# A decoder layer on eight cores: three tiles against two, half a period apart, with a stored bf16 copy of the weights

**Profiler page.** One profiled execution on the slowest core, in us unless ns is written; L12 is line 12 of the kernel. 1 busy time (PEld: TensorE's weight loads), 2 busy tenths in 40 slices (PEclk: granted clock), 3 DMA queues, 4 the chain that ended last, 5 costly groups with the idle time before them and its releaser, 6 DMA issues.

```text
span 2120.4 us, 41692 instructions; the slowest of 8 cores (2099.6 to 2120.4 us)
## 1 busy us (share of the span) xinstructions
PE 1878.8 (89%) x14744; PEld 1213.5 (57%) x14744; DVE 885.6 (42%) x1989; ACT 1054.1 (50%) x2001; POOL 220.9 (10%) x421
## 2 busy tenths in 40 slices
PE   6999898769989989988859999999998985999996
PEld 3555565545657756757646556655655654655663
DVE  2220466774342052155774342033116668445213
ACT  2322468885633231246786641242234988765122
POOL 1110111100111110001110000000110110000100
PEclk9999999879989989989979999999998997999998
DMA  9698557634499899657864454566653765424541
GB/s 184 109 185 131 85 90 128 119 61 80 97 171 169 150 174 178 119 89 118 143 111 80 112 88 76 94 130 120 119 97 53 119 112 101 77 44 80 100 70 68
DMA packets 78072, 234.91 MB, mean 111 GB/s; under 512 B 8080, under 2 KB 25360, under 8 KB 77456
## 3 DMA queue, kind: packets, MB, share of 16 engines
q0 software_dynamic: 60048, 208.53, 58.6%
q1 hardware_dynamic: 17824, 23.71, 3.8%
HBM read 428.78 MB, written 13.38 MB: 209 GB/s over the span
## 4 chain that ended last, share of the span: by engine, by line
PE 67%; DVE 13%; ACT 8%; issue 6%; DMA 5%; DVEq 1%; POOL 0%; ACTq 0%; SPq 0%; POOLq 0%
PE ps L553 55%; PE ps L722 5%; PE ps L659 2%; ACT L855 2%; DMA ring<-wgu 2%; PE ps L575 2%; DVE x_b L1137 2%; DVE yg_b L1135 1%; DVE yg_a L1118 1%; DMA ring<-taps 1%; PE ps L568 1%; PE ps L647 1%; PE ps L636 1%; DVE TX_b L1265 1%; PE ps L562 1%
## 5 line engine op out<-in xcount | busy, mean ns | idle before, releaser
L553 PE MATMUL ps<-yg_a,ring 128*128 128x384 bf16 x2976 | 526.0, 335 | 20.7 <-ACT TX_b L926 11.0
L553 PE MATMUL ps<-yg_b,ring 128*128 128x384 bf16 (+1 forms) x2976 | 456.6, 310 | 7.7 <-ACT TX_a L926 7.6
L553 PEld LDWEIGHTS ps<-yg_a,ring 128*128 128x128 bf16 x2976 | 296.4, 100 | 226.6 <-issue 48.9
L553 PEld LDWEIGHTS ps<-yg_b,ring 128*128 128x128 bf16 x2976 | 291.0, 98 | 152.5 <-issue 12.4
L553 PE MATMUL ps<-big_a,ring 128*128 128x384 bf16 x1248 | 215.8, 327 | 4.6 <-DMA ring<-wd 2.5
L855 ACT ACT_TABLE_LOAD x167 | 214.3, 1283 | 4.1 <-PEq L310 1.1
L553 PE MATMUL ps<-big_b,ring 128*128 128x384 bf16 (+2 forms) x1504 | 202.4, 286 | 7.0 <-DMA ring<-kTs 2.9
L1147 DVE TENSOR_TENSOR big_b<-Cp_b,ps 128x384 bf16<-128x384 f32 (+1 forms) x132 | 67.3, 510 | 311.4 <-PE ps L553 303.0
L907 ACT ACTIVATE Cp_a<-ps 128x384 f32<-128x384 f32 x132 | 64.9, 492 | 249.4 <-PE ps L553 236.4
L1147 DVE TENSOR_TENSOR big_a<-Cp_a,ps 128x384 bf16<-128x384 f32 x132 | 72.6, 553 | 246.7 <-PE ps L553 245.8
L553 PEld LDWEIGHTS ps<-big_a,ring 128*128 128x128 bf16 x1248 | 121.6, 98 | 84.5 <-issue 7.6
(11 more groups left out here) (265 smaller groups left out, 2427.3 us busy)
## 6 DMA issues: line engine op xcount, KB each, us to landing
ring<-wgu POOLq DMA_DIRECT2D x132, 512.0 KB, 9.8
ring<-wd POOLq DMA_DIRECT2D x66, 512.0 KB, 6.6
ring<-win POOLq DMA_DIRECT2D x48, 512.0 KB, 9.5
ring<-taps POOLq DMA_DIRECT2D x48, 512.0 KB, 8.4
ring<-wout POOLq DMA_DIRECT2D x24, 512.0 KB, 10.2
ring<-kTs POOLq DMA_DIRECT2D x16, 512.0 KB, 9.0
ring<-vs POOLq DMA_DIRECT2D x16, 512.0 KB, 11.3
ring<-taps POOLq DMA_DIRECT2D x24, 256.0 KB, 7.4
```

What stands on the lines that cost most here:

```text
L553: ins = pe.matmul(out, l, m, start=(k == 0), stop=(k == n - 1))
```

**Timings so far.**

| what | us |
|---|---|
| median of three runs | 2116.65 (2114.12 to 2365.04) |
| profiled execution, slowest core (7): span | 2120.4 |
| TensorE (PE) busy, of it | 1878.8 (89%) |
| VectorE (DVE) busy | 885.6 (42%) |
| ScalarE (ACT) busy | 1054.1 (50%) |
| of it 167 table loads | 214.3 |
| mean granted TensorE clock of core 7 | 0.940 |

**Reference program.**

```python
def decoder_layer(x, conv4_buf, lru_h0, conv31_buf, mem_k, mem_v, p):
    x = x + FFN_RES * rmsnorm(swiglu(rmsnorm(x, p['g_ff1_pre']), p['ff1_w_gate'], p['ff1_w_up'], p['ff1_w_down']), p['g_ff1_post'])
    mix, new_conv4, new_h, new_conv31 = token_mixer(rmsnorm(x, p['g_mix_pre']), conv4_buf, lru_h0, conv31_buf, p)
    x = x + rmsnorm(mix, p['g_mix_post'])
    x = x + rmsnorm(memory_attention(rmsnorm(x, p['g_mem_pre']), mem_k, mem_v, p['w_q'], p['w_o']), p['g_mem_post'])
    x = x + FFN_RES * rmsnorm(swiglu(rmsnorm(x, p['g_ff2_pre']), p['ff2_w_gate'], p['ff2_w_up'], p['ff2_w_down']), p['g_ff2_post'])
    return x, new_conv4, new_h, new_conv31

def swiglu(x, w_gate, w_up, w_down):
    return (jax.nn.silu(x @ w_gate) * (x @ w_up)) @ w_down

def token_mixer(h, conv4_buf, lru_h0, conv31_buf, p):
    z_x, z_g, z_v, z_gate = jnp.split(h @ p['w_in'], [D_LRU, 2 * D_LRU, 2 * D_LRU + D_CONV], axis=-1)
    xc, new_conv4 = causal_dwconv(z_x, conv4_buf, p['lru_conv_w'], p['lru_conv_b'])          # 4 taps
    lru, new_h = rg_lru(xc, lru_h0, ...)                    # gates, then h[t] = a[t] h[t-1] + u[t]
    y_lru = jax.nn.gelu(z_g) * lru
    c, new_conv31 = causal_dwconv(z_v * jax.nn.sigmoid(z_gate), conv31_buf, ...)             # 31 taps
    y_conf = jax.nn.silu(layernorm(c, p['conf_ln_g'], p['conf_ln_b']))
    return jnp.concatenate([y_lru, y_conf], axis=-1) @ p['w_out'], new_conv4, new_h, new_conv31
```

**Change tried.** The three passes over two sets become five tiles: a has 460, 460 and 456 prompt tokens, b 336 and 336 (with the 128 sample tokens beside one of them at each stage). The order of work is rewritten so that one set is in the mixer while the other is in feed-forward; only the first feed-forward (f0 of a's and b's first tiles) still shares its slabs, and all other tiles load their own. The mixer's temporaries exist once and not once for each set. The slabs of a's first tile are written by the SyncE queue to an internal bf16 tensor in HBM, and later tiles load from there. A buffer of the ring is free again only when its store is done too. PSUM is split: feed-forward rotates through two banks, everything else through four. In feed-forward silu(g) is made as g (1 + tanh(g / 2)), with the factor 1/2 moved into the gain behind it: ScalarE's tanh and one more VectorE operation for each of the 22 blocks. Results leave from another buffer, in four parts. The strings of letters, the sums over squares and the functions of the mixer are otherwise the same work under new names.

```diff
-W = 384
+W = 464
 J = W // 4
-NRING = 12
-NROT = 6
+NRING = 11
+FFN_BANKS = (0, 1)
+MIX_BANKS = (2, 3, 4, 5)
+TILES = [("a", 0), ("b", 0), ("a", 1), ("b", 1), ("a", 2)]
+PROMPT = {"a": [460, 460, 456], "b": [336, 336]}
+T0 = {"a": [0, 796, 1592], "b": [460, 1256]}
+TOGETHER = (("f0", "gu"), ("f0", "wd"))
...
+class Slabs:
+    def __init__(self, arrived):
+        self.arrived, self.order, self.number, self.free = arrived, [], {}, {}
+    def begin(self):
+        self.order, self.number = [], {}
+    def wait(self, engine, n):
+        engine.wait_ge(self.arrived[n % NRING].sem, 16 * (n // NRING + 1))
+    def use(self, pe, key):
+        if key not in self.number:
+            n = self.number[key] = len(self.order)
+            self.order.append(key)
+            self.wait(pe, n)
+        return self.number[key] % NRING
+    def done(self, pe, keys, sig, *event):
+        for key in keys:
+            self.free[self.number[key]] = (sig, event)
+class Banks:
+    def __init__(self):
+        self.of = {}
+        self.begin()
+    def begin(self):
+        self.turn, self.gone = {}, {}
+    def take(self, pe, name, pool, sig, *event):
+        n = self.turn.get(pool, 0)
+        self.turn[pool] = n + 1
+        b = pool[n % len(pool)]
+        if b in self.gone:
+            pe.wait_ge(*self.gone[b][0](*self.gone[b][1]))
+        self.gone[b] = (sig, event)
+        self.of[name] = b
+        return b
...
+def back_of(k):
+    return TILES[k][1], TILES[k][0]
+def tile_before(sid, si):
+    k = TILES.index((sid, si)) - 1
+    return back_of(k) if k >= 0 else None
+def ago(sid, si, c, n):
+    q = 8 * TILES.index((sid, si)) + c - n
+    return back_of(q // 8) + (q % 8,) if q >= 0 else None
+def held(sid, si, tag, kind, i):
+    if (sid, si) == TILES[1] and (tag, kind) in TOGETHER:
+        return TILES[0] + (tag, kind, i)
+    return (sid, si, tag, kind, i)
 def in_turn(engine, **streams):
...
+    for g in streams.values():
+        next(g, None)
+    for k in TURNS[engine]:
+        next(streams[k], None)
+    for k, g in streams.items():
+        assert next(g, "end") == "end", (engine, k)
...
+    cast_d = nc.dram_tensor("cast", [len(KINDS), 128, 2048], BF16, kind="Internal").ap()
...
+        TX = sb("TX", [128, 8, W], F32)
+        csum = sb("csum", [128, W], F32)
+        qsum = sb("qsum", [128, W], F32)
+        xcb = sb("xcb", [128, W], BF16)
+        Gp = [sb("Gp%d" % i, [128, 4, J], BF16) for i in range(2)]
+        Y = [sb("Y%d" % i, [128, 4, 8 + J], BF16) for i in range(2)]
+        Zx = [sb("Zx%d" % i, [128, 3 + W], BF16) for i in range(2)]
...
-            g.TX = sb("TX_" + sid, [128, 8, W], F32)
...
+                    sv = slab(*held(sid, si, tag, "gu", j))[:, :].rearrange("p (s k f) -> p s k f", s=2, k=8)
+                    if (sid, si, tag, j) == ("b", 0, "f0", 0):
+                        pe.wait_ge(*act_mem("v", 1, 1))
+                    b = bank(("gate", si, tag, sid, j), FFN_BANKS, dve_ffn, "silu2", si, tag, sid, j)
                     h_group(si, tag, g, b[:, :n], sv[:, 0], n, j == 0).then_inc(*pe_ffn.up("gate", si, tag, sid, j))
-                    b = bank(("up", si, tag, sid, j), dve_ffn, "mul", si, tag, sid, j)
+                    yield
+                    b = bank(("up", si, tag, sid, j), FFN_BANKS, dve_ffn, "mul", si, tag, sid, j)
                     h_group(si, tag, g, b[:, :n], sv[:, 1], n, False).then_inc(*pe_ffn.up("up", si, tag, sid, j))
...
+                    yield
+                    tables(GELU, SILU, EXPTANH)
                     act.wait_ge(*pe_ffn("gate", si, tag, sid, j))
                     if j >= 2:
                         act.wait_ge(*dve_ffn("mul", si, tag, sid, j - 2))
-                    act.activation(out=g.Cp[j % 2][:, :n], in_=ps[bank_of["gate", si, tag, sid, j]][:, :n], func=AF.Silu).then_inc(
-                        *act_ffn.up("silu", si, tag, sid, j))
+                    act.activation(out=g.Cp[j % 2][:, :n], in_=ps[bank_of["gate", si, tag, sid, j]][:, :n], func=AF.Tanh, scale=0.5).then_inc(
+                        *act_ffn.up("tanh", si, tag, sid, j))
                 li = 0 if tag == "f0" else 1
...
+                    dve.wait_ge(*act_ffn("tanh", si, tag, sid, j))
+                    dve.scalar_tensor_tensor(out=g.Cp[j % 2][:, :n], in0=g.Cp[j % 2][:, :n], scalar=1.0, in1=ps[bank_of["gate", si, tag, sid, j]][:, :n],
+                                             op0=ALU.add, op1=ALU.mult).then_inc(*dve_ffn.up("silu2", si, tag, sid, j))
+                    dve.wait_ge(*dve_ffn("silu2", si, tag, sid, j))
+                    yield
                     dve.wait_ge(*pe_ffn("up", si, tag, sid, j))
                     dve.tensor_tensor(out=g.big[:, j, :n], in0=g.Cp[j % 2][:, :n], in1=ps[bank_of["up", si, tag, sid, j]][:, :n], op=ALU.mult).then_inc(
                         *dve_ffn.up("mul", si, tag, sid, j))
...
                 if n >= NRING:
-                    pool.wait_ge(*slab_free[n - NRING])
-                pool.dma_start(out=ring[n % NRING][:, :src.shape[1]], in_=src).then_inc(slab_in[n % NRING].sem, 16)
-                if key[0] == S_IN and key[2] == "tp" and key[4] == 0:
+                    sig, event = slabs.free[n - NRING]
+                    pool.wait_ge(*sig(*event))
+                    if written_back(slabs.order[n - NRING]):
+                        pool.wait_ge(*slab_out[n % NRING](slabs.order[n - NRING][2:]))
+                if cast_before(key):
+                    first = slabs.number[TILES[0] + key[2:]]
+                    pool.wait_ge(*slab_out[first % NRING](key[2:]))
+                    src = cast_d[PLACE[key[2:]]][:, :wide]
...
+            def write_back():
+                for n, key in enumerate(slabs.order):
+                    if written_back(key):
+                        yield
+                        wide = source(*key).shape[1]
+                        slabs.wait(sp, n)
+                        sp.dma_start(out=cast_d[PLACE[key[2:]]][:, :wide], in_=ring[n % NRING][:, :wide]).then_inc(*slab_out[n % NRING].up(key[2:]))
```

More of the change, by code:

```diff
@@ L295, in in_turn @@
-def in_turn(engine, **streams):
-    due = {k: next(g, None) for k, g in streams.items()}
-    for k in TURNS.get(engine, ""):
-        assert due[k] is not None, (engine, k)
-        due[k] = next(streams[k], None)
-    while any(d is not None for d in due.values()):
-        k = min((d, k) for k, d in due.items() if d is not None)[1]
-        due[k] = next(streams[k], None)
-LOGEXP, GELU, SILU = "natural_log_exp_and_others", "gelu_apprx_tanh_and_others", "silu_and_others"
+def back_of(k):
+    return TILES[k][1], TILES[k][0]
@@ L590, in ffn @@
                     h_group(si, tag, g, b[:, :n], sv[:, 1], n, False).then_inc(*pe_ffn.up("up", si, tag, sid, j))
-                    freed((sid, si, tag, "gu", j), [(si, tag, "gu", j)], pe_ffn)
+                    slabs.done(pe, [held(sid, si, tag, "gu", j)], pe_ffn, "up", si, tag, sid, j)
                 for d in range(8):
-                    yield start(sid, si, tag, "dn", d)
-                    wd = {i: slab(si, tag, "wd", i) for i in wd_slabs(d)}
-                    if d == 0:
-                        pe.wait_ge(*dve_ffn("mul", si, tag, sid, NFC - 1))
@@ L666, in mix_back @@
                 ins.then_inc(*pe_mix.up("cv", si, sid, c))
-                freed((sid, si, "mx", "bk", c), [(si, "mx", "tp", c, i) for i in range(3)], pe_mix)
+                slabs.done(pe, [(sid, si, "mx", "tp", c, i) for i in range(3)], pe_mix, "cv", si, sid, c)
             def mix_gates(si, g, c):
@@ L686, in mixer @@
                     if c < 8:
[L687 to L688 removed]
+                        yield from mix_front(si, g, c)
                     if c:
[L690 to L691 removed]
+                        yield from mix_back(si, g, c - 1)
                     if c < 8:
[L693 to L694 removed]
+                        yield from mix_sort(si, g, c)
                     if c:
[L696 to L698 removed]
+                        yield from mix_gates(si, g, c - 1)
+                yield
                 jn = n // 4
[L700 removed]
+                if (sid, si) == ("a", 0):
                     pe.wait_ge(*in_back("back"))
@@ L723, in mixer @@
-                    ins.then_inc(*pe_norm.up("y", si, "mx", sid, d))
-                    freed((sid, si, "mx", "out", d), [(si, "mx", "out", d)], pe_norm)
+                    for half in range(2):
+                        yield
+                        sv = slab(sid, si, "mx", "out", d)[:, :].rearrange("p (k f) -> p k f", k=16)
+                        if half == 0:
+                            b = bank(("y", si, "mx", sid, d), MIX_BANKS, act_norm, "yg", si, "mx", sid, d)
+                            if d == 0:
+                                pe.wait_ge(*dve_mix("ylru", si, sid, 7))
+                        for k in range(8 * half, 8 * half + 8):
+                            if d == 0 and k >= 8:
+                                pe.wait_ge(*(act_mix if k % 2 else dve_mix)("conf", si, sid, k - 8))
```

(76 more changed lines are left out.)

886 lines of the change are left out of this document (360 added, 526 removed).

**Forecast.** TensorE was taken to bound the kernel: about 1840 us busy plus idle time of 25, 20, 50 and 45 us made 1980 us, and 40 us for first-tile DMA made 2020 us, 8 times in 10 between 1930 and 2140.

**Outcome.** Run time went up by 4.9%.

| | before | after |
|---|---|---|
| median, us | 2116.61 | 2221.11 |
| lowest to highest, us | 2114.12 to 2365.04 | 2219.97 to 2423.48 |
| profiled execution, slowest core: span | 2120.4 | 2220.0 |
| PE busy | 1878.8 | 1890.3 |
| PE not busy | 241.6 | 329.7 |

The ratio of after to before is 1.0489 (95% interval 1.0472 to 1.0505): the change costs 104 us. Between the two profiled executions the difference is 99.6 us, of which 88.1 us are new idle time of TensorE and 11.5 us busy time. The highest times are executions in which the cores of one die had a lower granted clock; all ratios here leave such executions out.

What follows compares the result with a forecast made beforehand.

Steps and rivals of the forecast that it cites:

- 20 at the end: End of the kernel: about 20 us of TensorE idle, as in the last stretch of before, where 18 us are idle.
- The extra VectorE operation costs 130 us of an engine with room: Feed-forward: the added VectorE operation, 220 times some 0.6 us, costs 130 us of an engine with room.
- I add 40 us: a's first tile: most casts and stores fall there, some 600 us of DMA in some 550 us of work; 40 us added.
- The total of 1503 us of DMA: Whole kernel: cast slabs 495 us, stores 213 us and reloads 795 us make 1503 us, three quarters of the span.
- 25 us idle at the start: Start of the kernel: about 25 us of TensorE idle time.
- The 50 us for a's third mixer: a's third tile: an estimated 50 us idle while it runs its mixer and norms almost alone.
- The 45 us of other waits: No place named: 45 us of other TensorE waits, added to those of start, end and a's third tile.
- A mixer always beside a feed-forward: Whole kernel: one set's mixer always runs beside a feed-forward, from which a clock near 0.96 was expected.
- a clock near 0.96: TensorE's granted clock: near 0.96 where before had 0.940, so about 1840 us busy.
- the 39 us from the clock: TensorE busy time: some 39 us less than the 1878.8 us of before, through the higher clock.
- The rival named as strongest: Reloads of stored bf16 slabs go no faster per byte than casts; DMA bounds every stretch, about 2200 us; slower by over 2%: 0.20.

**Why the prediction was wrong.**

The forecast was 2020 us in a range of 1930 to 2140, faster with a chance of 0.62. Measured were 2221.11 us against 2116.61, a ratio of 1.0489. Of the 200 us between the forecast and the profiled execution (2220.0 us), 50 us are busy time of TensorE (1890 us, forecast 1840) and 150 us idle time (330 us, forecast 180: 25 at the start, 20 at the end, 50 in the last mixer, 45 of other waits, 40 for DMA in the first tile). Gains are given by the ratios to the kernel before and, second, by the mean span of the eight cores of the profiled executions, which was 2109.5 us before and 2208.8 us after.

**The main cause** is four costs that came with the change, which add up. Against the 104 us of loss, taking them out one at a time gave back 50 or 47 us (the added VectorE operation of silu), 48 or 41 us (the stores of 114 of the 122 cast slabs), 26 or 22 us (holding back slab loads until the first x had landed) and 22 or 13 us (the x loads of later tiles). Taking out all four gave 141 or 128 us and a kernel at 0.9823 of the time of before (0.9748 to 0.9898). What is left of the change, mainly the half period between the sets and the larger tiles, is thus worth 37 us (22 to 53 by the interval, 28 by the spans), and that is an upper bound, as this kernel also leaves out loads of x that the kernel before has; with the four costs it is 104 us slower.

**"The extra VectorE operation costs 130 us of an engine with room": this step failed.** The busy time was sized well, about 133 us, and VectorE was busy for 44% of the span. The forecast put its price for TensorE at nothing. But feed-forward has only two PSUM banks, and the operation stands between one gate product and the next in the same bank. TensorE waited 40.8 us for it by name, and where feed-forward ran alone a block took 3.30 us with it and 3.10 without. Leaving it out gave 50 or 47 us, at a ratio of 1.0251 (1.0184 to 1.0319). An engine's room says nothing of an operation inside a loop through a buffer. The Trainium skill, Perfetto Trace Analysis, section Optimizing Tensor Performance, says that independent groups of matmuls should rotate through different PSUM banks, so that draining one overlaps the next group. The trace agrees: with two banks, the 1.55 us of one group of eight cover a drain of 0.55 us, and not one of 0.55 + 0.63 us with the hand-overs between the engines, for which the 3.30 us leave some 0.57 us (3.30 - 1.55 - 1.18). Whether a third bank would pay was not tried.

**"I add 40 us" for the DMA of the first tile: borne out.** The forecast counted casts and stores of the first tile as one load, 600 us of DMA in 550 us of work. With 114 of the 122 stores gone, 48 or 41 us went, nearly all of them in a's first mixer or before it: a's first LayerNorm output came 45 us earlier, the last one 39 us. With all stores kept and most of that tile's casts and stores cut to a quarter of their width the gain was the same (1.0252 against 1.0261), so once the stores are out of the way the casts cost nothing more. Whether the stores cost bytes or hold the ring's buffers too long stays open; of the chain that ended last, 26 us between 360 and 520 us are loads that waited for a store. The total of 1503 us of DMA was nearly met: the two queues took 67.2% of 2220.0 us, 1492 us, some of it for x and results. The Trainium skill, DMA: Bandwidth & Descriptors, sections Issuing engines are not separate DMA queues and Rules for kernel authors, says that DMAs issued from different engines share the same 16 DMA engines, so another issuing queue brings no bandwidth. The trace agrees in that the stores, issued from SyncE, and the casts, issued from GpSimd, together held a share of 1.03 from 400 to 500 us while TensorE was busy for 49%.

**"25 us idle at the start": failed.** The kernel before stood still for 25 us in its first 120, but the start was rewritten: b's first x and the keys and values of the memory now come ahead of feed-forward. TensorE was busy for 8.6 of the first 60 us, where it had been 39.3, and idle for 61 of the first 120. b's last x part landed 42 us after its issue, beside slab casts; holding those back brought the first feed-forward matmuls from 72.4 to 50.9 us and gave 26 us, with an interval of 1.0263 to 1.0467 around the ratio, or 22 us by the spans. Of the 36 us by which the start missed its term some 14 us remain.

**The x loads of later tiles were not in the sum: this failed.** Before, the next x landed in a buffer of its own while the set was still in attention. After, it can land only when the last feed-forward is through with x. The chain that ended last held 8.9, 17.5 and 20.4 us for it; without these loads 22 or 13 us went.

**The idle terms of the middle.** The 50 us for a's third mixer were too many: from 1750 to 1960 us TensorE was idle for 28. The 45 us of other waits were far too few: outside the first 120 us, the first mixer (340 to 520 us), the third and the last 120 us it was idle for 154 us. The waits for the added operation and for later x lie mostly there.

**"A mixer always beside a feed-forward" and a clock near 0.96: half right.** Later mixers are denser, 91% busy at a clock of 0.95 in a stretch where before had 68 to 70% at 0.81 to 0.86, and the waits for LayerNorm's output fell from 45.5 to 11.1 us. But the first mixer has no partner: it ran at 74% busy even with the stores gone. The mean clock stayed at 0.940, so the 39 us from the clock did not come. From 400 to 500 us, where TensorE was busy for 49%, the granted clock was 0.78, a mixture of the two levels of 1.2 and 2.4 GHz; in the first 100 us, with 42% busy, it was 1.00. With all four costs out the cores had 0.947 to 0.956, near the forecast.

**Right:** the work of TensorE did not change: 1890.3 us busy at 0.940 are 1777 us at full clock, against 1766 of before. The end is as dense as forecast: 22.5 us idle in the last 120, forecast 20. The rival named as strongest, that reloads of bf16 slabs are as dear as casts, is refuted: a kernel that casts for every tile took 2355.78 us, a ratio of 1.1085, at 162 GB/s on the cast queue where the changed kernel moved 252 GB/s. The time did end near that rival's 2200 us, for other reasons.

**Left open.** The waits for the sums of squares before each stage rose from 40.8 to 98.3 us and still had 70.5 us with all four costs out. ScalarE's table loads went from 167 to 213, 59 us more of its time. No run took either apart.

**What to carry to other kernels.**

A new operation on a half-idle engine is free only if the buffers on either side of it are deep enough: count the time from one write of a bank to the next, hand-overs between engines included, not the engine's busy share. When an order of work is rewritten, its start and its turns from tile to tile are new too and have to be costed anew, above all where a prefetch buffer was given up for larger tiles. A gain that lies in interleaving two phases is missing in the first period, in which the offset between them is still to be made.

**What the runs showed of the hardware.**

A cast queue and a store queue at full share together moved 217 GB/s from 400 to 500 us, and reloads without a cast beside x loads 299 to 310 GB/s in short stretches (1245 to 1265 and 1608 to 1640 us); casts alone stayed at about 160 to 170. A full share in a stretch was no proof that TensorE waited for DMA. With the stores gone the DMA share was 0.96 from 340 to 460 us; with casts and stores at a quarter it was 0.50, and TensorE was busy for 89.4 and 88.8 of the 120 us. In the kernel before, the share was 1.04 from 600 to 700 us and TensorE busy for 99.7 of 100.
